# A diffusion-transformer layer on eight cores: conv matmuls, one tile's transposes and a modulation vector change places in the ConvFFN, and squares change places in the prelude

**Profile.** The page is one execution under the profiler, slowest core; times in us unless marked ns, Lnnn a source line. Parts: engine busy times, 40 slices in busy tenths (PEclk is TensorE's granted clock), DMA queues, the critical chain, the costliest instruction groups (busy, mean ns, idle before and its releaser), DMA issues.

```text
span 1323.6 us, 17514 instructions; the slowest of 8 cores (1318.0 to 1323.6 us)
## 1 busy us (share of the span) xinstructions
PE 1184.9 (90%) x5554; PEld 549.3 (41%) x5634; DVE 1001.9 (76%) x787; ACT 680.0 (51%) x883; POOL 231.3 (17%) x370
## 2 busy tenths in 40 slices
PE   6779979898888877889997886999989999999997
PEld 1454434343343332334543442455534444444443
DVE  0579999658899987735554998898899899999322
ACT  1562233778899988113654575554544444443111
POOL 0141222000000000201112332221121222322000
PEclk9799989999999988889998997999989999999999
DMA  9947324544344342983434437698377776675231
GB/s 288 287 118 180 88 56 120 122 114 131 108 124 116 84 112 80 185 205 96 164 123 88 116 84 145 95 145 145 58 119 116 119 125 116 115 127 107 65 116 75
DMA packets 68264, 164.69 MB, mean 124 GB/s; under 512 B 13760, under 2 KB 15184, under 8 KB 66128
## 3 DMA queue, kind: packets, MB, share of 16 engines
q0 software_dynamic: 32288, 66.60, 33.2%
q1 hardware_dynamic: 28976, 95.40, 21.2%
q10 hardware_dynamic: 6912, 1.58, 0.6%
HBM read 166.42 MB, written 34.35 MB: 152 GB/s over the span
## 4 chain that ended last, share of the span: by engine, by line
PE 62%; DVE 15%; ACT 10%; issue 6%; DMA 5%; POOL 0%; SPq 0%; ACTq 0%; DVEq 0%; another core or an unknown queue 0%; POOLq 0%
PE psum L809 12%; PE psum L775 12%; PE psum L790 12%; PE psum L475 6%; DVE arena L1315 4%; DVE arena L1318 4%; DMA arena<-t1S 3%; PE psum L757 3%; PE psum L649 2%; PE psum L511 2%; PE psum L629 2%; PE psum L747 2%; ACT arena L1133 2%; PE psum L801 2%; PE psum L638 2%
## 5 line engine op out<-in xcount | busy, mean ns | idle before, releaser
L1461 DVE SCALAR_TENSOR_TENSOR arena<-arena 128x1024 f32<-128x1024 f32 x328 | 401.0, 1280 | 27.3 <-ACT arena L1180 12.7
L475 PE MATMUL psum<-arena 128*128 128x512 bf16 x1001 | 234.9, 385 | 8.8 <-ACT arena L1047 7.2
L790 PE MATMUL psum<-arena 128*128 128x512 bf16 x768 | 177.7, 386 | 7.3 <-DVE arena L1474 7.3
L775 PE MATMUL psum<-arena 128*128 128x512 bf16 x768 | 177.4, 385 | 2.7 <-ACT arena L1156 2.7
L809 PE MATMUL psum<-arena 128*128 128x512 bf16 x745 | 164.7, 379 | 1.9 <-DVE arena L1484 0.7
L475 PEld LDWEIGHTS psum<-arena 128*128 128x128 bf16 x1024 | 100.2, 99 | 129.4 <-issue 21.1
L775 PEld LDWEIGHTS psum<-arena 128*128 128x128 bf16 x768 | 75.9, 100 | 95.4 <-issue 10.9
L790 PEld LDWEIGHTS psum<-arena 128*128 128x128 bf16 x768 | 74.4, 99 | 96.9 <-issue 14.4
L809 PEld LDWEIGHTS psum<-arena 128*128 128x128 bf16 x768 | 75.1, 98 | 91.4 <-issue 1.0
L1153 ACT ACTIVATE arena<-psum 128x1024 f32<-128x1024 f32 x48 | 49.1, 1023 | 87.3 <-PE psum L775 68.2
L1024 ACT ACTIVATE arena<-psum,arena 128x1024 f32<-128x1024 f32 (+1 forms) x96 | 78.4, 917 | 6.3 <-PE psum L475 2.1
(11 more groups left out here) (137 smaller groups left out, 1682.8 us busy)
## 6 DMA issues: line engine op xcount, KB each, us to landing
arena<-wup POOLq DMA_DIRECT2D x96, 256.0 KB, 6.4
arena<-xtok SPq DMA_DIRECT2D x32, 512.0 KB, 18.3
arena<-wmod SPq DMA_DIRECT2D x24, 512.0 KB, 12.7
arena<-arena POOLq DMA_DIRECT2D x24, 512.0 KB, 5.5
arena<-win POOLq DMA_DIRECT2D x40, 256.0 KB, 5.1
gelS<-arena SPq DMA_DIRECT2D x8, 1024.0 KB, 7.2
arena<-wmodt SPq DMA_DIRECT2D x16, 512.0 KB, 4.9
arena<-gelS SPq DMA_DIRECT2D x8, 1024.0 KB, 5.0
```

What stands on the lines that cost most here:

```text
L475: i = e.matmul(out, wt[:, k * 128:(k + 1) * 128], src[:, k, :], start=k == 0, stop=k == 7)
L775: m = e.matmul(rows(out, 128), wgb[u % 3][:, k * 128:(k + 1) * 128], hf4[:, t0 + 4 * p:t0 + 4 * p + 4, k, :], start=k == 0, stop=k == 7)
L790: m = e.matmul(rows(out, 128), wub[u % 3][:, k * 128:(k + 1) * 128], hf4[:, t0 + 4 * p:t0 + 4 * p + 4, k, :], start=k == 0, stop=k == 7)
L1461: e.scalar_tensor_tensor(out=rows(sums_of(u), 64), in0=gp3s[u % 3][:, dy:dy + 16, dx:dx + 64], scalar=V("ffn_conv_w", t * 24 + j), in1=row ...
```

**Timings so far.**

| what | value |
|---|---|
| median of 3 runs | 1322.19 us (1322.14 to 1322.54) |
| profiled execution, its own time | 1325.2 us |
| its span on the slowest core (core 4) | 1323.6 us |
| spans of the 8 cores | 1318.0 to 1323.6 us |
| mean granted TensorE clock of the cores | 0.962 to 0.972 |
| TensorE matmuls busy | 1184.9 us (90%) |
| VectorE busy | 1001.9 us (76%) |
| ScalarE busy | 680.0 us (51%) |
| GpSimd busy | 231.3 us (17%) |
| chain that ended last | TensorE 62%, VectorE 15%, ScalarE 10%, issue 6%, DMA 5% |

**Task.**

```python
def rmsnorm(x, g):
    return x * lax.rsqrt(jnp.mean(x * x, axis=-1, keepdims=True) + EPS) * g

def conv_ffn(h, rows, cols, p):                    # rows 32, cols 64, D_FF 3072
    g, u = jnp.split(h @ p['w_up'], 2, axis=-1)
    g = lax.conv_general_dilated(g.reshape(B, rows, cols, D_FF), p['ffn_conv_w'], (1, 1), 'SAME',
                                 feature_group_count=D_FF, ...).reshape(B, L, D_FF) + p['ffn_conv_b']
    return (jax.nn.gelu(g) * u) @ p['w_down']      # 3x3 depthwise conv

sh1, sc1, ga1, sh2, sc2, ga2 = split(jax.nn.silu(c) @ w_mod + b_mod, 6)
hx = rmsnorm(x, g_pre_mix) * (1.0 + sc1) + sh1
mix_x = ...   # input projection, pooling mixer, bidirectional RG-LRU, merge, output projection
x = x + ga1 * rmsnorm(mix_x, g_post_mix)
fx = conv_ffn(rmsnorm(x, g_pre_ffn) * (1.0 + sc2) + sh2, rows, GRID_W, p)
x = x + ga2 * rmsnorm(fx, g_post_ffn)
```

**Patch.** The transposes of tile 9 move from ahead of the first gate matmuls into step 0, behind the gates of block 2, and ScalarE's copies of them (`hidden(9)`) likewise. `conv_top(u + 2)` at the end of step u becomes `conv_top(u + 1)` between `fg` and `fu`, and `tap0` of these blocks moves from the end of a step to the beginning of the next. The eight `modulate` calls of `ga2` move from steps 12 to 19 to steps 23 to 25, with one of their three weight buffers changed, and what uses them moves from steps 20 to 25 to steps 26 to 28. In the prelude the squares of tiles 0 to 3 stand ahead of the fourth row copy, the small `cn1` load goes ahead of the modulation weights, and its reciprocal goes ahead of the first scaling.

```diff
-        mg_slots = [arena[:, 0:1024], yn[1], yn[2]]
+        mg_slots = [xt[2], yn[1], yn[2]]
+        GA2_AT = {23: (40, 41, 42), 24: (43, 44, 45), 25: (46, 47)}
...
 (TensorE)
-            tr(9)
             e.wait_ge(*s_hf[8, 7])
             fg(0)
             fg(1)
             for u in range(49):
...
                     fg(u + 2)
+                if u + 1 in PT:
+                    conv_top(u + 1)
                 if u:
                     fu(u - 1)
+                if u == 0:
+                    tr(9)
                 if 2 <= u < 8:
                     tr(8 + u)
                 if u < 6:
                     mix(10 + u)
-                if u + 2 in PT:
-                    conv_top(u + 2)
-                if u == 12:
+                if u == 23:
                     out = hold(s_modA["ga2"], 5)
-                if 12 <= u < 20:
-                    e.wait_ge(*d_mg[(u - 12) % 3][28 + u])
-                    modulate(28 + u, mg_slots[(u - 12) % 3], out[:, 2 * (u - 12):2 * (u - 12) + 2])
-                if u == 24:
+                for i in GA2_AT.get(u, ()):
+                    e.wait_ge(*d_mg[(i - 40) % 3][i])
+                    modulate(i, mg_slots[(i - 40) % 3], out[:, 2 * (i - 40):2 * (i - 40) + 2])
+                if u == 27:
                     e.wait_ge(*s_der["GG2"])
                     turn_gain(1, GG2, 5)
...
 (ScalarE, prelude)
             for q in range(3):
                 row_in(q)
-            square(0)
-            square(1)
+            for t in range(4):
+                square(t)
             row_in(3)
-            square(2)
-            square(3)
...
 (ScalarE, ConvFFN)
-            hidden(9)
             gate(0)
             tap0(0)
             gate(1)
             for u in range(49):
+                if u == 0:
+                    hidden(9)
...
-                if u < 11:
+                if u < 11 or u + 1 in PT:
                     tap0(u + 1)
...
-                if u == 25:
+                if u == 28:
                     gain_in(1, 5)
-                if u == 20:
+                if u == 26:
                     e.wait_ge(pe_done, full["mod", 47])
...
                     gelu(u - 1)
-                    if u < 46:
+                    if u < 46 and u + 2 not in PT:
                         tap0(u + 2)
...
 (VectorE)
-            normed(0)
             e.wait_ge(*d_cn1[0])
             e.reciprocal(out=cn1, in_=cn1).then_inc(*s_cn1.tick(0))
+            normed(0)
...
-                if u == 22:
+                if u == 26:
                     e.wait_ge(*s_modA["ga2"])
...
 (SyncE, DMA issue)
             e.dma_start(out=vecs, in_=vecs_d[:, :]).then_inc(*d_vecs.tick(0))
+            e.dma_start(out=cn1, in_=cnt_d[0:1, :].partition_broadcast(128)).then_inc(*d_cn1.tick(0))
...
-            load_xa(0)
-            e.dma_start(out=cn1, in_=cnt_d[0:1, :].partition_broadcast(128)).then_inc(*d_cn1.tick(0))
-            for g in range(1, 5):
+            for g in range(5):
                 load_xa(g)
...
             def load_mg(i):
                 e.wait_ge(pe_done, full["mod", i - 3] if i > 42 else full["tr", 14, 1])
+                if i == 40:
+                    e.wait_ge(*d_x1[2].last)
```

**Effect.** Run time went up by 1.0%.

The changed kernel takes 1336.09 us (median of 6 runs) beside 1322.37 us for the kernel before in the same measurement: 1.0101 times as long, 95% interval 1.0087 to 1.0115. The forecast was 1313 us; the change is slower by 13.7 us. One run of each kernel was in a slower state (1363.6 and 1436.2 us), and in the runs further down some cores show a lower granted clock for part of the kernel: the ratio leaves such runs out, and further down stretches of the trace are compared, not whole times.

What follows compares the result with a forecast made beforehand. Three places were taken to count, with work running from queue to queue so that shifts carry to the end: prelude -3.5 us, tile 9 about -3.4, steps 9 to 21 with the half change -2.3; together -9.2, giving 1313 us, range 1306 to 1321.

Steps and rivals of the forecast that it cites:

- the price of the moved modulations at the half change: Between the image halves: a VectorE wait of 3.96 us hides part of the modulations; the rest and later copies cost about 3.4.
- The conv order's loop: Steps 9 to 21: ScalarE copies the conv sum before freeing the gate's banks; about 9.2 us a step, 13 steps gain about 4.
- The first steps: Start of the ConvFFN, before the 13 steps that lose modulations: claimed to gain 1.7 us.
- The prelude: Before the first transposes: squares first and an early reciprocal start this chain some 4 us sooner, loads take part back; -3.5 us.
- Tile 9: At the first gates: they start at about 700.5 us, but taps wait behind tile 9's copies; VectorE gains only about 3.4 us.
- The slow outcome that the forecast allowed: Whole kernel about 1330 us: modulations exposed (+13.5), ScalarE loop 0.7 us a step longer, prelude held by loads; slower 0.08.

**Why the prediction was wrong.**

The forecast was 9.2 us faster, as a sum of five terms; the kernel became 13.7 us slower. The main cause is a bad exchange. Eight narrow modulations (matmuls of 2 columns) moved to the half change, the stretch from the gates of block 25 to the first down-projection. There they stand side by side, TensorE's granted clock fell to half among them, and the stretch became 17.8 us longer (37.6 to 55.4 us). The 13 steps they came from, between the gates of blocks 11 and 24, became only 3.4 us shorter (123.4 to 120.0), since the new order of the conv matmuls held these steps.

- **The step that failed is the price of the moved modulations at the half change.** It was put at about 3.4 us, with a part of the 13.5 us of modulations hidden in a wait of 3.96 us for VectorE and each still costing 1.7 us. It measured 17.8 us. In groups of three they took 7.9 us instead of 5, and the next gate matmuls about 6.0 us instead of 3.6, because the clock fell from 2.4 to 1.2 GHz while they ran (0.63 granted in the mean). The forecast took the rate of single modulations between wide matmuls for groups of three. With the same modulations in the same three steps, but each behind eight wide matmuls, the clock stayed at 1.00 and the stretch took 43.2 us: some 12 us are due to the grouping. Nor did the 3.4 us follow from its own numbers, as 13.5 less 3.96 leaves 9.5. It came near the price at full clock all the same: with the modulations in their old steps, and all else changed, the stretch took 39.3 us, so 3.9 of the 43.2 us are theirs. The waits for VectorE in this stretch were more than the one: on core 1 three before the change, 7.7 us in sum, and 1.8 us after it.
- **The conv order's loop was foreseen and of the size foreseen, but not the whole of its cost.** With the conv matmuls ahead of the up-projection, ScalarE copies their sum before it frees the gates' banks. About 9.2 us a step was forecast, 9.15 measured, and a gain of about 4 us over 13 steps against 3.4. With the conv matmuls alone put back, the 13 steps took 109.8 us: the order took 10.2 of the 13.6 us that the modulations had freed. It also cost 1.3 us in the step to the gates of block 25. At the half change it cost 1.6 us by itself (39.3 against 37.7 us, both with the modulations in their old steps). Beside the moved modulations it was about 5 us (55.4 against 50.0): with the conv matmuls back the cores took 46.9 to 55.1 us there, as the clock stayed low for a shorter or longer time. What sets that time stays open.
- **The first steps lost instead of gaining 1.7 us.** From the first gates to those of block 11 the changed kernel takes 136.4 us; with conv order and modulations undone, and tile 9 still moved, it takes 134.0. So the conv order costs 2.4 us there. ScalarE's wait now stands ahead of the gates instead of the conv matmuls, and is longer: the gates of blocks 9 and 10 wait 5.34 and 5.33 us for ScalarE, where the conv matmuls waited 4.63 us before. The clock is no part of it: from the gates of block 8 to those of block 11 the granted clock was 0.81 before and 0.82 after (cores 4 and 1).
- **The prelude won more than the forecast 3.5 us.** In the median of the 8 cores the first pooling operation on VectorE starts at 80.0 us instead of 84.8, -4.8; 2.9 us of that are there at the first transposes, and the rest comes from the later groups of tiles.
- **Tile 9 agrees.** Prelude and the later place of tile 9's transposes were forecast at -6.9 us together; the earlier start of the first gates (-12.2 us) and the longer stretch behind it (+4.0, measured with the two other parts undone) make -8.2 us. If the prelude's 4.8 us carry through, 3.4 are left for tile 9, as forecast; no run changed tile 9 alone.
- **What each of the two parts costs.** From the first gates to the end the kernel takes 618.9 us with neither, 617.5 with the moved modulations alone, 628.3 with the conv order alone, 637.8 with both. Alone, the moved modulations are nearly neutral (-1.4 us) and the conv order costs 9.4 us; together they cost 18.9, or 10.9 more than the sum. Of these, 5.6 lie in the 13 steps, where beside the loop of 9.15 us the modulations' leaving brings 8.0 us instead of 13.6, and 3.8 at the half change. Undoing the conv order alone gives back most (20.3 us); undoing the modulations alone gives back 9.5.
- **The slow outcome that the forecast allowed came by another way.** It gave about 1330 us for exposed modulations (13.5 us), a loop 0.7 us a step longer and a held prelude. The loop did not grow and the prelude won; the modulations cost more than their time at full clock.

The Trainium skill, in "TensorE: Matmul & The Clock Gate", section "What's actually happening", says that the clock is released by activity and falls back when TensorE has been idle. The first steps agree: 5.61 us of gates, begun at a granted clock of 0.50, behind 5.34 us of idle time. At the half change the clock fell without idle time: TensorE's records fill 8.00 of 8.00 us there, and the measurement decides.

That a sum one block ahead is what keeps the step at 8.45 us rests on two orders that lack it (9.15 us, and 9.73 with the copy of the sum behind the gate copies) and the one that has it; no run changed the lead alone. The whole times of the single parts are subtractions, not measured times.

**What to carry to other kernels.**

Work moved into a gap has to fit it, and narrow matmuls are best left scattered: side by side they took the clock from the wide ones behind them (55.4 us), while the same ones between wide matmuls left it up (43.2 us). Before freeing time on an engine, look for the loop that will set the step next; here ScalarE's copy between two uses of the same banks held it at 9.15 us where TensorE needed 8.45. A result that another engine needs may be worth making a whole step ahead: here the order that did so had the shortest step, though no run changed that alone.

**What was not expected of the hardware.**

TensorE's granted clock fell without any idle time in its record: 48 matmuls of 2 columns in a row took 7.89 us and ended at 1.2 GHz (granted 1.00 in the first 2.5 us, 0.50 in the last 5.1), and the 16 gate matmuls behind them took 6.10 us instead of 3.62. Sixteen of them between wide matmuls took 1.84 us and left the clock at 1.00.
